# One split step ahead of the block change, accumulating transfers a unit earlier, and two more dummy groups at entry

## The chip, the cores and the metric

The kernel runs on one core of a Trainium2 chip. The time is that of the device in microseconds (us) of one execution of the whole program; lower is better. The engines of the core are PE (TensorE, matmuls), DVE (VectorE), ACT (ScalarE), POOL (GpSimd) and SP (SyncE, which here only issues transfers). Each runs its own queue in order and waits on semaphores.

## What is computed

One layer of an encoder over 1024 tokens of width 1024 (f32), cut to what matters here:

```python
h = _rmsnorm(x, norm_mix_g[l])
proj = h @ w_in[l]                      # q, k, v of three attention branches, forget logits, gates
...
o_a = _diff_attention(...)              # 4 heads x 2 maps, chunk-causal
o_b = _chunk_band_attention(...)        # 8 heads, band of 9 chunks
o_c = _forgetting_attention(...)        # 8 heads, causal, cumulative log-forget bias
merged = (g[:, :, 0] * (o_a @ w_br_a[l])
          + g[:, :, 1] * (o_b @ w_br_b[l])
          + g[:, :, 2] * (o_c @ w_br_c[l]))
x = x + merged @ w_out[l]
h = _rmsnorm(x, norm_ffn_g[l])
gt, up = jnp.split(h @ w_gate_up[l], 2, axis=-1)
x = x + (jax.nn.silu(gt) * up) @ w_down[l]
```

and a final RMSNorm.

## The kernel before

**Precision.** Each f32 operand of a matmul is split into a high and a low part (ACT copies the high part, DVE or POOL subtracts it to get the low one), and a product is three matmuls: hi by hi, hi by lo, lo by hi. In the trace these are lines L220, L221, L222 (`three_passes`) and L1390, L1391, L1392 (`out_step`).

**Blocks.** The program has four blocks in a row, each with its own code for all five engines: `block_norm`, `block_attention`, `block_merge` and `block_ffn`. At the end of a block all engines meet; none starts the next one until the last has come.

**Entry (`block_norm`).** x is loaded in eight tiles of 128 tokens. DVE and ACT square, normalize and scale them, PE turns 128x128 pieces of them (`turn_block`, L535), ACT and DVE take h_hi and h_lo out of PSUM. After the first half's turns PE makes small table products (`cut`, L554), the forget gate's logits (`forget`, L565, L567), the turns of the second half, and from then on the first projections (`project`, L220 to L222). Their weights come as slabs: SP loads w_raw, ACT makes w_hi (L388), POOL makes w_lo in four parts (L355), and the projection waits part by part. `keep_busy(n)` (L582) issues n matmuls of the identity by itself, whose results nobody reads; they stand between waits of PE for the norm's statistics.

**Attention (`block_attention`).** Twelve units, 0 to 11, each a pair of heads or a head of a branch; units 0 to 3 are branch A, 4 to 7 branch B, 8 to 11 branch C. On PE, ACT and DVE branch A and branch B are a hardware loop each, with two iterations of two units: units (0, 1), (2, 3), and (4, 5), (6, 7). So there is a jump back in the code between units 1 and 2 and between units 5 and 6. Branch C is written out, and so are all units on POOL and SP. While unit u's attention runs, PE makes the projections of unit u + 1, from slabs 3u + 3, 3u + 4 and 3u + 5 (`piece`, 8 pieces of 6 matmuls per slab). Slabs have two buffers. ACT makes w_hi (L920), and POOL makes w_lo (`split_lo`, L852); PE waits for it at the slab's first piece (`w_split`). POOL's order in its unit u is: slabs 3u + 4 and 3u + 5, a mask for the bias of the next unit, slab 3u + 6. In units 0, 1 and 2 it also makes sums of blocks of h for later (`make_sum`, L871, L883, L886); the last, of unit 2, stands behind slab 12 and ahead of slab 13. SP's unit 3 begins with the store of that sum, the store of unit 2's heads and the load of the next bias.

**Weight sums of the output projection.** `merged @ w_out` is made with seven products in place of eight (Strassen's scheme on halves), for which sums of blocks of w_out are needed: T1, T3, T2, T4. At the end of unit 1, SP copies four blocks of w_out to DRAM (`OUT_BEGINS`, L820), and POOL adds to them by transfers that accumulate (`add_out`, L897), each sum in two transfers of 512 KB. `OUT_ADDED_AT` says at the end of which unit of POOL's queue which sums are made.

**The output projection's steps.** A product has four steps (k), a step is 12 matmuls (`out_step` for four tiles of tokens), and its operands stand in a ring of eight slots. The operands of the first four steps (`OUT_EARLY`) are split by ACT (L1752, L1754) and DVE (L1900) during the last branch products of `block_merge`, and PE runs these steps at that block's end. Steps 4 to 27 are split in `block_ffn` (ACT L2341, L2345; DVE L2578 for a sum, L2549 and L2552 for the low parts), where PE waits for each (`out_low`). DVE takes the first product out of PSUM after `out_begun`.

Of the kernel before, what the change touches and what calls it, by code (L numbers as in the profile page):

```python
# [63 lines left out]
A_VEC = A_SPAN + P - 1  # L64
B_VEC = B_SPAN + P - 1
EARLY_UNITS = 2
OUT_RING, OUT_EARLY = 8, 4
PLAIN_BANKS, PLAIN_EARLY = (5, 7), 2
LOW_K = 2
LOW_ROW = 32  # L70
KH = KT // 2
# [154 lines left out]
def block_norm(nc, ps, keep, scratch, x_tiles, norm_mix_g, w_in_k, b_forget, diff_lambda, diff_subln_g,  # L226
               t5_table, b_rel_table, norm_ffn_g, t5_onehot, rel_onehot):
    h_hi, h_lo = keep["h_hi"], keep["h_lo"]
    with ExitStack() as ctx:  # L229
# [28 lines left out]
        mean_done, root_done, rstd_done = sem("mean_done"), sem("root_done"), sem("rstd_done")  # L258
# [267 lines left out]
        def _(pe):  # L526
# [6 lines left out]
            def turn_block(g, j):  # L533
                half, k = divmod(g, KT)
                return nc.tensor.transpose(turn_bank(g)[:, j * P:(j + 1) * P],  # L535
                                           x_all[:, 4 * half + j, k * P:(k + 1) * P], ident[:, :])
# [42 lines left out]
            def keep_busy(times):  # L579

                for _ in range(times):
                    nc.tensor.transpose(bank(ps, FORGET_BANK, P), ident[:, :], ident[:, :])  # L582
# [4 lines left out]
            keep_busy(12)  # L587
            pe.wait_ge(squared_act, 2)
            keep_busy(9)
            pe.wait_ge(scaled, 2)  # L590
            for j in range(2):
                for g in range(4):
                    turn_block(g, j)
            pe.wait_ge(scaled_act, 1)
            for g in range(4):
                turn_block(g, 2)
# [10 lines left out]
            for j, (by_dve, by_act) in enumerate(((4, 1), (5, 1), (6, 1), (6, 2))):  # L607
                pe.wait_ge(scaled, by_dve)
                pe.wait_ge(scaled_act, by_act)
                for g in range(KT, KT + 4):  # L610
                    last = turn_block(g, j)
# [37 lines left out]
def block_attention(nc, ps, keep, scratch, w_in_k, w_out):  # L649
    h_hi, h_lo, ident = keep["h_hi"], keep["h_lo"], keep["ident_r"][:, :].bitcast(F32)  # L650
    with ExitStack() as ctx:
# [94 lines left out]
        OUT_T1, OUT_T3, OUT_T2, OUT_T4 = range(4)  # L746
        OUT_BEGINS = ((0, 0), (0, 1), (0, 0), (1, 0))
        OUT_BEGUN_AT = 1
        OUT_ADDED_AT = {3: (OUT_T1, OUT_T3), 5: (OUT_T2,), 7: (OUT_T4,)}
        out_sums, out_sums_made = scratch["out_sums"], keep["out_sums_made"]  # L750

        block = ctx.enter_context(nc.Block())
# [630 lines left out]
def out_step(nc, ps, keep, n, t):  # L1383

    p, k = divmod(n, KH)
    a, w = keep["out"]["ring"][n % OUT_RING]
    rows = slice(t * P, (t + 1) * P)
    out = bank(ps, (4, 0)[p % 2] + t)
    first, last, onto = k == 0 and p in (0, 1, 5), k == KH - 1, p in (2, 3, 4, 6)
    nc.tensor.matmul(out, a[:, 0, rows], w[:, 0, :], start=first, stop=False, skip_group_check=onto)  # L1390
    nc.tensor.matmul(out, a[:, 0, rows], w[:, 1, :], start=False, stop=False, skip_group_check=onto)  # L1391
    return nc.tensor.matmul(out, a[:, 1, rows], w[:, 0, :], start=False, stop=last, skip_group_check=onto)  # L1392
# [11 lines left out]
def block_merge(nc, ps, keep, scratch, merged, x_tiles, w_in_k, w_br, w_out):  # L1404
# [4 lines left out]
    with ExitStack() as ctx:  # L1409
# [493 lines left out]
        def _(pe):  # L1903
# [58 lines left out]
                pair(f)  # L1962
            for q in range(TILES):
                branch(q)
            for n in range(OUT_EARLY):
                pe.wait_ge(out_low, 2 * n + 2)
                for t in range(TT // 2):
                    last = out_step(nc, ps, keep, n, t)
            last.then_inc(keep["out_begun"], 1)

def block_ffn(nc, ps, keep, scratch, merged, x_tiles, w_out, w_gate_up, w_down, final_norm_g, out):
# [6 lines left out]
    with ExitStack() as ctx:  # L1980
# [908 lines left out]
        def _(pe):  # L2889
# [55 lines left out]
                        last = nc.tensor.transpose(turn_bank(g)[:, j * P:(j + 1) * P], normed[:, j, k * P:(k + 1) * P], ident[:, :])  # L2945
                    last.then_inc(turned, 1)

            for p in range(OUT_PRODUCTS):
                if p >= 2:
                    pe.wait_ge(out_taken, 4 * (p - 1))  # L2950
                by_tile = range(KH - TILE_STEPS, KH) if p >= OUT_PRODUCTS - 2 else ()
                for k in range(0 if p else OUT_EARLY, KH):
                    if k in by_tile:
                        continue
                    n = KH * p + k
                    pe.wait_ge(out_low, out_lows(n))
                    for t in range(4):
                        last = out_step(nc, ps, keep, n, t)
                    last.then_inc(out_stepped, 1)
                for t in range(4 if by_tile else 0):  # L2960
                    for k in by_tile:
                        pe.wait_ge(out_low, out_lows(KH * p + k))
                        last = out_step(nc, ps, keep, KH * p + k, t)
                    last.then_inc(out_tile, 1)
# [88 lines left out]
```

## Time and profile before

| | us |
|---|---|
| median of 3 runs | 1841.39 (1836.36 to 1843.25) |
| the profiled execution | 1841.46 |
| its span, first to last instruction | 1839.6 |
| PE busy | 1815.4 (99%) |
| DVE busy | 1248.5 (68%) |
| ACT busy | 899.2 (49%) |
| POOL busy | 355.8 (19%) |

Times in the rows below are counted from the start of the span. PE's busy time holds matmuls whose ends are modelled, so that neighbours overlap; the distance from start to start is what a matmul costs. In brackets behind an instruction stands how long its engine was idle before it and what ended that; "issue" there means that the profile shows nothing it waited for. "PEclk" is the granted clock of PE as a share of full speed: 1.00 is 2.4 GHz, 0.50 is 1.2 GHz.

### The profile page before, as it was taken

How to read it: one execution, taken by the hardware profiler on the slowest of the kernel's cores; microseconds unless marked ns; L12 is line 12 of the kernel's file. 1: busy time of each engine (PE TensorE's matmuls, PEld its weight loads, DVE VectorE, ACT ScalarE, POOL GpSimd, SP SyncE). 2: the span in 40 equal slices, each digit the busy share in tenths (PEclk: the TensorE clock that was granted, in tenths of full speed). 3: DMA queues.
4: the chain of work that ended last, by engine and by line, in shares of the span. 5: the costliest groups of instructions: out<-in, count | busy, mean ns of one | idle time of the engine just before them, and what ended most of it. 6: DMA issues, size and time to landing. Idle time of an engine off the chain costs nothing. (4 is left out here: it accounts for less than half of the span.)

```text
span 1839.6 us, 26070 instructions
## 1 busy us (share of the span) xinstructions
PE 1815.4 (99%) x9031; PEld 1527.0 (83%) x9031; DVE 1248.5 (68%) x2374; ACT 899.2 (49%) x1742; POOL 355.8 (19%) x350
## 2 busy tenths in 40 slices
PE   8999999999999999999999999999999999999998
PEld 5888888887888888888888887888888888888886
DVE  4467666666667866686655777887766876776675
ACT  5555656666666766654333223653232333344444
POOL 2346343111120111013320000002323223200011
PEclk8999999999999999999999999999999999999999
DMA  7436336132332223153326573135656576469522
GB/s 238 141 107 192 94 94 129 38 79 74 91 96 65 58 81 115 61 174 116 114 99 229 181 245 133 58 115 174 226 172 217 183 236 233 147 251 400 195 84 92
DMA packets 195945, 268.01 MB, mean 146 GB/s; under 512 B 9988, under 2 KB 132996, under 8 KB 191864
## 3 DMA queue, kind: packets, MB, share of 16 engines
q1 hardware_dynamic: 191944, 262.07, 43.2%
q0 software_dynamic: 1664, 4.19, 1.6%
q8 instruction: 63, 1.03, 0.2%
q10 hardware_dynamic: 2224, 0.30, 0.1%
q14 instruction: 50, 0.41, 0.1%
HBM read 187.82 MB, written 80.02 MB: 146 GB/s over the span
## 5 line engine op out<-in xcount | busy, mean ns | idle before, releaser
L220 PE MATMUL ps<-h_hi,w_hi 128*128 128x512 f32 x888 | 362.0, 408 | 1.7 <-PEq L229 0.4
L222 PE MATMUL ps<-h_hi,w_lo 128*128 128x512 f32 x888 | 347.6, 391 | 0.0
L221 PE MATMUL ps<-h_lo,w_hi 128*128 128x512 f32 x888 | 347.4, 391 | 0.0
L852 POOL TENSOR_TENSOR w_lo<-w_raw,w_hi 128x256 fp32r<-128x256 f32 x148 | 109.3, 779 | 480.1 <-ACT w_hi L920 480.1
L222 PEld LDWEIGHTS ps<-h_hi,w_lo 128*128 128x128 f32 x888 | 167.0, 188 | 37.2
L220 PEld LDWEIGHTS ps<-h_hi,w_hi 128*128 128x128 f32 x888 | 167.7, 189 | 34.7 <-DVE q_stack L1059 2.0
L221 PEld LDWEIGHTS ps<-h_lo,w_hi 128*128 128x128 f32 x888 | 167.8, 189 | 29.0
L1088 DVE CUSTOM_DVE_ANT_0 probs_bc<-ps,bias 128x640 f32<-128x640 f32 (+7 forms) x128 | 90.5, 707 | 81.1 <-PE ps L1244 32.0
L2283 POOL TENSOR_TENSOR bias<-w_raw 128x512 f32<-128x512 f32 x19 | 26.5, 1393 | 517.2 <-DMA w_raw<-in_w_gate_up 517.2
L220 PE MATMUL ps<-down_ring_w,down_ring_a 128*128 128x512 f32 x308 | 119.8, 389 | 0.0
L221 PE MATMUL ps<-down_ring_w,down_ring_a 128*128 128x512 f32 x308 | 119.8, 389 | 0.0
L222 PE MATMUL ps<-down_ring_w,down_ring_a 128*128 128x512 f32 x308 | 119.8, 389 | 0.0
L975 ACT ACTIVATE probs_tb_hi<-ps 128x384 fp32r<-128x384 f32 (+2 forms) x192 | 82.0, 462 | 55.9 <-PE ps L1270 53.9
L1109 DVE TENSOR_TENSOR probs_tb_lo<-ps,probs_tb_hi 128x384 fp32r<-128x384 f32 (+2 forms) x192 | 93.4, 514 | 15.3 <-ACT probs_tb_hi L975 14.4
L2404 ACT ACTIVATE w_hi<-bias 128x512 fp32r<-128x512 f32 x60 | 37.9, 633 | 130.0 <-POOL bias L2283 88.2
L1241 PE MATMUL ps<-k_stack,q_stack 128*128 128x320 f32 (+5 forms) x288 | 97.1, 341 | 0.7 <-DVE neg_max L1088 0.7
L1242 PE MATMUL ps<-k_stack,q_stack 128*128 128x320 f32 (+5 forms) x288 | 94.7, 332 | 0.0
L220 PE MATMUL ps<-h_hi,w_lo 128*128 128x512 f32 x240 | 93.4, 389 | 0.0
L221 PE MATMUL ps<-h_lo,w_lo 128*128 128x512 f32 x240 | 93.4, 389 | 0.0
L2661 DVE TENSOR_TENSOR bias_half<-bias,w_hi 128x512 fp32r<-128x512 f32 x60 | 48.2, 831 | 52.8 <-POOL bias L2286 29.3
L1270 PE MATMUL ps<-ident_r,probs_bc 128*128 128x128 f32 x528 | 80.3, 276 | 3.1 <-ACT probs_bc L962 3.1
L2714 DVE TENSOR_TENSOR bias<-bias,ps 128x512 f32<-128x512 f32 x120 | 80.1, 681 | 3.4 <-PE ps L222 2.7
(365 smaller groups left out, 4465.9 us busy)
## 6 DMA issues: line engine op xcount, KB each, us to landing
w_raw<-in_w_in SPq DMA_DIRECT2D x50, 512.0 KB, 5.5
w_raw<-in_w_gate_up SPq DMA_DIRECT2D x44, 512.0 KB, 4.0
k_stack<-k_stack SPq DMA_DIRECT2D x24, 512.0 KB, 5.4
gate_in<-gates_scratch SPq DMA_DIRECT2D x24, 512.0 KB, 3.8
down_rows<-in_w_down SPq DMA_DIRECT2D x11, 1024.0 KB, 7.0
hidden_scratch<-hidden_stage SPq DMA_DIRECT2D x22, 512.0 KB, 4.8
weight_sums_scratch<-weight_sums SPq DMA_DIRECT2D x11, 1024.0 KB, 4.9
gates_scratch<-gate_sigmoid SPq DMA_DIRECT2D x21, 512.0 KB, 3.4
```

Of the source, the lines that this page charges most:

```text
L220: nc.tensor.matmul(out, w_hi, x_hi, start=first, stop=False)
L221: nc.tensor.matmul(out, w_hi, x_lo, start=False, stop=False)
L222: return nc.tensor.matmul(out, w_lo, x_hi, start=False, stop=last)
L852: last = nc.gpsimd.tensor_tensor(w_lo[part], w_raw[part], w_hi[part].bitcast(F32), ALU.subtract)
L975: nc.scalar.activation(turned_place(ptb_hi, b, i, m, tile, size), turn_bank[lc % 2][:, 0:size * P].rearrange("p (t q) -> p t q", q=P), ACT ...
L1088: nc.vector.tensor_tensor_reduce(out=row_view(probs_of(b, s)[:, 0:n * P], n), in0=scores_view(s, n), in1=row_view(window, n), scale=-1.0, ...
L1109: nc.vector.tensor_tensor(turned_place(ptb_lo, b, i, m, tile, size), turn_bank[lc % 2][:, 0:size * P].rearrange("p (t q) -> p t q", q=P), ...
L1241: nc.tensor.matmul(dst, q, k_st[:, par, 2 * m, keys], start=True, stop=False)
L1242: last_one = nc.tensor.matmul(dst, q, k_st[:, par, 2 * m + 1, keys], start=False, stop=not diagonal)
L1270: last = nc.tensor.transpose(turn_bank[lc % 2][:, x * P:(x + 1) * P], src[:, tile * P:(tile + 1) * P], ident[:, :])
L2661: nc.vector.tensor_tensor(c_lo[n], raw[n], c_hi[n].bitcast(F32), ALU.subtract).then_inc(low, 1)
L2714: nc.vector.tensor_tensor(dst, a, bank(ps, BANK_OF[p]), ALU.add).then_inc(joined, 1)
```

## The change

Three things are changed.

1. Of the four steps that PE ran ahead of the last block change one stays there (`OUT_FIRST` = 1). The other three open PE's part of `block_ffn`. They are still split in `block_merge`, and `out_begun` is counted after them.
2. The adding transfers move one unit earlier in POOL's queue: T1 and T3 from the end of unit 3 to the end of unit 2, T2 from 5 to 4, T4 from 7 to 6. These are ends of the first unit of an iteration of PE's, ACT's and DVE's loops, where they were ends of the second.
3. PE gets two more groups of dummy matmuls at entry: 8 after the wait for the first mean, and 9 between the turns of the first two tiles and those of the third.

```diff
-OUT_RING, OUT_EARLY = 8, 4
+OUT_RING, OUT_EARLY, OUT_FIRST = 8, 4, 1
...
             keep_busy(9)
+            pe.wait_ge(mean_done, 1)
+            keep_busy(8)
             pe.wait_ge(scaled, 2)
             for j in range(2):
                 for g in range(4):
                     turn_block(g, j)
+            keep_busy(9)
             pe.wait_ge(scaled_act, 1)
...
-        OUT_ADDED_AT = {3: (OUT_T1, OUT_T3), 5: (OUT_T2,), 7: (OUT_T4,)}
+        OUT_ADDED_AT = {2: (OUT_T1, OUT_T3), 4: (OUT_T2,), 6: (OUT_T4,)}
...
-            for n in range(OUT_EARLY):
+            for n in range(OUT_FIRST):
                 pe.wait_ge(out_low, 2 * n + 2)
                 for t in range(TT // 2):
-                    last = out_step(nc, ps, keep, n, t)
-            last.then_inc(keep["out_begun"], 1)
+                    out_step(nc, ps, keep, n, t)
...
-            for p in range(OUT_PRODUCTS):
+            for n in range(OUT_FIRST, OUT_EARLY):
+                for t in range(4):
+                    last = out_step(nc, ps, keep, n, t)
+            last.then_inc(keep["out_begun"], 1)
+            for p in range(1, OUT_PRODUCTS):
                 if p >= 2:
                     pe.wait_ge(out_taken, 4 * (p - 1))
                 by_tile = range(KH - TILE_STEPS, KH) if p >= OUT_PRODUCTS - 2 else ()
-                for k in range(0 if p else OUT_EARLY, KH):
+                for k in range(KH):
```

The order of instructions on POOL from the end of its unit 2 on, before: the sums (L871), then slab 13 and slab 14 (L852), the mask, slab 15, and only then the four transfers.

```order
L871 TENSOR_TENSOR gate_sum_stage<-gate_sum_stage,h_lo 128x512 [waits t_sums] x8
L852 TENSOR_TENSOR w_lo<-w_raw,w_hi 128x256 [waits w_hi_done]
L852 TENSOR_TENSOR w_lo<-w_raw,w_hi 128x256 x3
L852 TENSOR_TENSOR w_lo<-w_raw,w_hi 128x256 [waits w_hi_done,w_split]
L852 TENSOR_TENSOR w_lo<-w_raw,w_hi 128x256 x3
L842 MEMSET bias 64x2x64 [waits bias_loaded0,bias_stored,w_split]
L843 MEMSET bias 64x2x64
L852 TENSOR_TENSOR w_lo<-w_raw,w_hi 128x256 [waits w_hi_done,bias_masked,bias_cut]
L852 TENSOR_TENSOR w_lo<-w_raw,w_hi 128x256 x3
L897 DMA out_sums_scratch<-in_w_out 128x2x512 [waits first_heads_loaded,w_split]
L897 DMA out_sums_scratch<-in_w_out 128x2x512
```

The same place on POOL now (lines are three higher: L874, L900 and L855 were L871, L897 and L852):

```order
L874 TENSOR_TENSOR gate_sum_stage<-gate_sum_stage,h_lo 128x512 [waits t_sums] x8
L900 DMA out_sums_scratch<-in_w_out 128x2x512 [waits first_heads_loaded]
L900 DMA out_sums_scratch<-in_w_out 128x2x512
L900 DMA out_sums_scratch<-in_w_out 128x2x512 [waits first_heads_loaded]
L900 DMA out_sums_scratch<-in_w_out 128x2x512
L855 TENSOR_TENSOR w_lo<-w_raw,w_hi 128x256 [waits w_hi_done]
L855 TENSOR_TENSOR w_lo<-w_raw,w_hi 128x256 x3
```

The four transfers of T1 and T3 moved from behind slab 15 to ahead of slab 13.

PE's queue at the entry, before and now, from the dummies after the wait for ACT's squares to the turns of the third tile:

```order
L582 MATMUL ps<-ident 128x128 [waits squared_act]
L582 MATMUL ps<-ident 128x128 x8
L535 MATMUL ps<-ident,x_all 128x128 [waits x_scaled]
L535 MATMUL ps<-ident,x_all 128x128 x7
L535 MATMUL ps<-ident,x_all 128x128 [waits x_scaled_act]
```

```order
L582 MATMUL ps<-ident 128x128 [waits squared_act]
L582 MATMUL ps<-ident 128x128 x8
L582 MATMUL ps<-ident 128x128 [waits mean_done]
L582 MATMUL ps<-ident 128x128 x7
L535 MATMUL ps<-ident,x_all 128x128 [waits x_scaled]
L535 MATMUL ps<-ident,x_all 128x128 x7
L582 MATMUL ps<-ident 128x128 x9
```

Eight dummies came in ahead of the first turns, nine between the turns of two tiles. Of the output projection's steps the last branch product is now followed by 12 matmuls of `out_step` before PE leaves the block, where it was 48.

## Rows read from the trace of the kernel before

**Rows 1.** PE's waits over the span: us in total, times, longest; the first entry.
```profile
PE ps L1270 <- ACT probs_bc L962: 3.1, 1, 3.1
```
**Rows 2.** PE's timeline into unit 6: start us, us, instruction, [idle before, releaser].
```profile
417.52 0.33 PE L1241 MATMUL ps<-k_stack,q_stack 128*128 128x128 f32 x1 [0.72 <-DVE neg_max L1088]
...
421.07 0.47 PE L1270 MATMUL ps<-ident_r,probs_bc 128*128 128x128 f32 x1 [3.12 <-ACT probs_bc L962]
...
421.77 0.63 PE L221 MATMUL ps<-h_lo,w_hi 128*128 128x512 f32 x1
422.19 0.63 PE L222 MATMUL ps<-h_hi,w_lo 128*128 128x512 f32 x1
```
**Rows 3.** DVE's timeline: its first instruction of unit 2 and of unit 6.
```profile
187.04 0.29 DVE L1088 CUSTOM_DVE_ANT_0 probs_a<-ps,bias 128x128 f32<-128x128 f32 x1 [0.44 <-issue]
...
417.16 0.29 DVE L1088 CUSTOM_DVE_ANT_0 probs_bc<-ps,bias 128x128 f32<-128x128 f32 x1 [6.37 <-issue]
```
**Rows 4.** PE's timeline at two block changes: into block_attention, and into block_ffn.
```profile
61.17 0.47 PE L220 MATMUL ps<-h_hi,w_hi 128*128 128x512 f32 x1 [0.45 <-PEq L229]
...
1111.56 0.39 PE L1390 MATMUL ps<-out_ring_w,out_ring_a 128*128 128x512 f32 x1
...
1125.66 0.50 PE L1390 MATMUL ps<-out_ring_w,out_ring_a 128*128 128x512 f32 x1 [3.06 <-DVE out_ring_w L2552]
```
**Rows 5.** PE's timeline at the entry: dummies (L582), turns (L535), first projection (L220).
```profile
2.42 5.38 PE L582 MATMUL ps<-ident 128*128 128x128 f32 x24 [2.42 <-POOL ident L339]
8.31 2.52 PE L582 MATMUL ps<-ident 128*128 128x128 f32 x21 [0.52 <-DVE ssq L455]
12.55 1.53 PE L535 MATMUL ps<-ident,x_all 128*128 128x128 f32 x12 [1.71 <-DVE x_all L468]
14.79 0.66 PE L535 MATMUL ps<-ident,x_all 128*128 128x128 f32 x4 [0.72 <-DVE x_all L468]
16.83 3.29 PE L535 MATMUL ps<-ident,x_all 128*128 128x128 f32 x16 [1.38 <-DVE h_lo L474]
...
31.85 0.47 PE L220 MATMUL ps<-h_hi,w_hi 128*128 128x512 f32 x1
```
**Rows 6.** Windows: length, busy (x count) of PE, PEld, DVE, ACT, POOL; PEclk, DMA share, GB/s.
```profile
18.00:19.00 1.00, 1.00 (x6) 0.85 (x5) 1.00 (x3) 1.00 (x3) 1.00 (x3) 0.50 1.04 359
28.00:29.00 1.00, 1.00 (x5) 0.45 (x4) 0.00 (x0) 0.00 (x0) 1.00 (x3) 0.91 0.00 0
```
**Rows 7.** POOL's timeline at the entry: the four parts of the first slab's w_lo.
```profile
27.54 2.83 POOL L355 TENSOR_TENSOR w_lo<-w_raw,w_hi 128x256 fp32r<-128x256 f32 x4 [7.01 <-ACT w_hi L388]
```
**Rows 8.** POOL's timeline: end of unit 2, slab 13, transfers of unit 3, slab 16.
```profile
231.27 11.06 POOL L871 TENSOR_TENSOR gate_sum_stage<-gate_sum_stage,h_lo 128x512 f32<-128x512 f32 x8
250.42 2.84 POOL L852 TENSOR_TENSOR w_lo<-w_raw,w_hi 128x256 fp32r<-128x256 f32 x4 [8.09 <-ACT w_hi L920]
...
281.17 1.33 POOL L897 DMA_DIRECT2D out_sums_scratch<-in_w_out  x1 [0.32 <-POOL w_lo L852]
289.00 1.19 POOL L897 DMA_DIRECT2D out_sums_scratch<-in_w_out  x1 [6.50 <-issue]
...
304.99 3.26 POOL L852 TENSOR_TENSOR w_lo<-w_raw,w_hi 128x256 fp32r<-128x256 f32 x4
```
**Rows 9.** PE's timeline: the first matmul on slab 13.
```profile
254.26 0.40 PE L220 MATMUL ps<-h_hi,w_hi 128*128 128x512 f32 x1
```
**Rows 10.** ACT's timeline: w_hi of slab 16.
```profile
302.69 1.04 ACT L920 ACTIVATE w_hi<-w_raw 128x1024 fp32r<-128x1024 f32 x1
```
**Rows 11.** POOL's timeline: slab 19's split, T2's second transfer, T4's two.
```profile
360.41 2.89 POOL L852 TENSOR_TENSOR w_lo<-w_raw,w_hi 128x256 fp32r<-128x256 f32 x4 [16.67 <-ACT w_hi L920]
...
408.73 0.80 POOL L897 DMA_DIRECT2D out_sums_scratch<-out_sums_scratch  x1 [7.05 <-issue]
...
519.81 1.68 POOL L897 DMA_DIRECT2D out_sums_scratch<-out_sums_scratch  x2 [0.30 <-POOL w_lo L852]
```
**Rows 12.** Source line L897, all eight adding transfers: issue to landing.
```profile
DMA to landing us min/median/max: 6.7/7.6/9.6
```

## The prediction

> **What bounds the kernel now.** I read the waits of TensorE (PE) first: over the whole span the first and longest entry of its list is 3.1 us in all [rows 1]. PE is the bound nearly everywhere, so an edit can gain only where PE itself is seen waiting or slowed, and whatever delays PE anywhere else goes straight into the time. Then I read PE's timeline at each place that the change touches, and at each the engine that PE waits for.
>
> Three places give something back. The first is the step from unit 5 to unit 6, where the engines' code jumps back from the end of an iteration. PE waits 0.72 and 3.12 us there, and the matmuls that follow stand 0.42 us apart, where they stand 0.23 us apart elsewhere [rows 2]. Behind it DVE sits 6.37 us with no wait that the profile shows, before its first instruction of unit 6; at the other jump, into unit 2, that is 0.44 us [rows 3]. The second is the change to the last block: 48 matmuls of the split steps run from 1111.56, then PE is idle 3.06 us [rows 4]. The third is the entry: PE idles 1.71, 0.72 and 1.38 us between the turns of x [rows 5], and then the granted clock is 0.50 (1.2 GHz of 2.4), with 0.91 as the mean of the microsecond in which it comes back [rows 6].
>
> **Split steps.** Four steps, 48 matmuls, end at 1122.60 (1125.66 less the gap of 3.06), so a matmul takes 11.04 / 48 = 0.23 us. With one step ahead of the change, PE reaches it 36 x 0.23 = 8.3 us earlier; DVE and ACT, which have no work left there, start splitting step 4 then, while PE runs the other 36 matmuls in the new block. The gap held the block change and that first split in a row; the 8.3 us of matmuls now cover the split, and what is left is what another block change shows, 0.45 us [rows 4]. Gain 3.06 - 0.45 = 2.6 us, at least 2.0 if code of the new block comes late, at most 3.0. The first take of a product on DVE now waits for the third of the moved steps; it is due about then anyway and PE is not waiting for it.
>
> **Dummy groups at entry.** A dummy at full clock takes 2.52 / 21 = 0.12 us [rows 5]. Eight fit into the idle 1.71 us (0.96). The nine after the first eight turns take 1.1 us and have only 0.72 us of idle to fill, so the turns of the fourth tile, and with them ACT's and DVE's first h pieces, come about 0.3 us later. If the clock now stays up, the turns, table products and forget product from 16.83 to 31.85 shorten by up to half of the 10 us at half clock. But the projection at 31.85 cannot start before the first w_lo part of its slab, 27.54 + 2.83/4 = 28.3 [rows 7], with the 0.3 us 28.6: gain at most 3.2 us. Idle time is left all the same (about 0.7 us before the first turn, 1.4 us before the fifth group), so the clock may still fall, at the same time or later. Ends -3.2 and +0.3; I take -1.8, a little past the middle, because the idle times ahead of the fall are what is filled.
>
> **The adds, where they leave.** T2's adds no longer run at the jump into unit 6. POOL issued the second of them at 408.73 [rows 11], DVE's last instruction of unit 5 ended at 410.8, and the adds take 6.7 to 9.6 us to land [rows 12], so they were in flight for most or all of DVE's 6.37 us; at the jump into unit 2 no add was in flight. I take the whole stall as gone: 0.72 + 3.12 + six matmuls x 0.2 = 5.0 us. The other end is 0, if the jump alone costs it. The Trainium skill, Runtime: NRT & Kernel Launch, section Instruction fetch mechanics, says that a taken branch out of the loaded pages forces a fetch by DMA before execution goes on. By that rule a part of the 6.37 us would stay; the 0.44 us of the other jump speaks for little, and no row separates the two.
>
> **The adds, where they arrive.** T1 and T3 are four DMAs on POOL's own queue. In unit 3 the first was issued at 281.17, and the slab split behind them began at 304.99, 23.8 us on, although ACT had its w_hi ready at 303.73 [rows 8, 10]. POOL was held: each of these DMAs went out only when the one ahead had landed (idle 6.50 us before the second; three of the four show such an idle time). That cost nothing there, because after slab 15 POOL has nothing else until slab 16. At the end of unit 2 it has: the gate sums end at 231.27 + 11.06 = 242.33, and POOL's next slab split runs at 250.42 to 253.26, for slab 13, whose first matmul PE issues at 254.26 [rows 8, 9]. The slack is 1.0 us. With the adds ahead: 242.33 + 0.33 + 23.8 = 266.5, + 2.84 for the split = 269.3, against 254.26. **PE stalls 15.1 us**, with all that is queued behind it; ACT and DVE run dry, and PE has no slack to make it up. As unit 3 begins SP also issues a store of gate sums, a store of heads and a bias load, so the first add lands later; the slowest add took 9.6 us against a middle one of 7.6 [rows 12]. I take 1.2 us for that, ends 0 and 2.0: a stall of 16.3. After it the clock is down: at the jump into unit 6 that cost 1.2 us, and at the start 24 dummies took 5.38 us instead of 2.9 [rows 5], 2.5 us. I take 1.9. Together +18.2 us (16.3 to 19.6).
>
> T2 at the end of unit 4 and T4 at the end of unit 6 cost nothing: there POOL is held some 8.7 us (0.80 and the 7.05 idle before it, and the first add's own issue) and 1.7 us, inside a pause of 16.67 us that POOL has before the next slab's w_hi (one of two such pauses is shown) [rows 11].
>
> The Trainium skill, DMA: Bandwidth & Descriptors, section Rules for kernel authors, advises to issue a DMA early and wait late, since its fixed cost then overlaps. By it T1 and T3 a unit earlier would be free on POOL, and the sum would lose its 18.2 us. The rows differ: the issuing engine itself stood idle until each landing.
>
> **Sum.** The profiled execution took 1841.46 us (span 1839.6), the median of the runs is 1841.39, so the two are one number. 1841.5 - 2.6 - 1.8 - 5.0 + 18.2 = **1850.3 us**, +0.48%. Its ends: 1841.5 + 16.3 - 3.0 - 3.2 - 5.0 = 1846.6, and 1841.5 + 19.6 - 2.0 + 0.3 - 0 = 1859.4.
>
> **Rivals.**
> (1) POOL is not held. The waits between adds stand under "issue", which names no releaser, and T4's two adds went out within 1.68 us [rows 11]. If what holds them is not the DMA ahead but something of unit 3, the four go out in some 5 us, slab 13 is split in time, and the sum loses its 18.2 us: 1832.1, or 1830.7 with the whole entry gain. Against it: four of five pairs waited, each until just after a landing (281.17 + 7.6 = 288.8, next at 289.00), and the DMAs and their order are the same after the change. Chance 0.17. This ends on the fast side.
> (2) The jump keeps its stall. DVE's 6.37 us is the fetch behind the heads store and the bias load that SP issues at the same moment; those stay. Then those 5.0 us are not gained: 1855.3, which decides for slower as soon as more than a tenth of the stall stays. For it: the jump into unit 2, which went well, is that of another loop with a shorter body. Against it: SP issues the same two transfers there. Chance 0.18.
> (3) The clock at entry. It stays up (1848.9) or falls as before (1852.4); both are inside the range, about even, and counted in the chances of the forecast and of rival 2.
> (4) The change does what it says with the stall smaller: the waits between adds shorten, since DMA is quiet while PE stands. Two of them shorter by 6 us each would give 1838. Chance 0.05.
> The forecast, a stall of some 16 us with the jump cured, has 0.60.
>
> **How the numbers follow.** A difference of 0.5%, 9.2 us, is about what a measurement of this kernel can tell from no change. The forecast lies at that edge (1850.6): of its 0.60 I count 0.33 as within and 0.27 as slower; rival 2 adds 0.15 to slower and 0.03 to within, rival 4 0.05 to within; rival 1 lies at the other edge (1832.2) and gives 0.12 to faster and 0.05 to within. Faster 0.12, within 0.46, slower 0.42. The range runs from 1838, rival 4, to 1860, the high end; it leaves out rival 1, 0.17. The likeliest case alone: 1846 to 1857.
>
> **What would show it.** Right: a PE wait of 15 to 18 us for POOL's w_lo at about 254, the four adds at 242 to 266 some 7 to 8 us apart; no wait above 1 us at the jump into unit 6 (about 428), DVE's gap before it under 2 us; 36 split-step matmuls after a gap of about 0.4 us at the last block change; in the entry fewer microseconds at clock 0.50 between 18 and 28, and the first projection at 29 to 31 instead of 31.85. Wrong: adds back to back at 242, or PE passing slab 13 without a wait; a DVE gap of 6 us at the jump with no add in flight; a wait for out_ring_w after the block change.

## The result and the profile after

| | before | now |
|---|---|---|
| median of 6 runs, us | 1842.27 (1836.36 to 1843.92) | 1853.01 (1851.97 to 1854.48) |
| the profiled execution, us | 1841.46 | 1852.82 |
| its span, us | 1839.6 | 1851.0 |

The ratio is 1.0066, with a 95% interval from 1.0049 to 1.0082: slower by 0.66%, 11.4 us between the two profiled executions. Two executions further down, one of the kernel before at 2255.78 us and one of the changed kernel with its old transfers at 6477.95 us, count as slow and are left out of every median, range and ratio.

PE's waits over the span, the kernel now (us in total, times, longest). The first entry answers to [rows 1]; the longest wait went from 3.1 to 20.2 us.

```profile
PE ps L220 <- POOL w_lo L855: 20.2, 1, 20.2
PE ps L582 <- POOL ident L339: 2.4, 1, 2.4
PE ps L1273 <- DVE probs_a L1138: 1.8, 4, 0.6
```

**Where the 11.4 us come from.** The same instruction is looked up in both traces; what changes between two such places happened between them.

| place | before | now | difference | step |
|---|---|---|---|---|
| PE's first matmul of `block_attention` | 61.17 | 57.37 | -3.80 | entry, -3.80 |
| PE, first L1273 group after 176 us (L1270 before) | 179.95 | 176.94 | -3.01 | one DVE instruction of unit 0, +0.79 |
| ACT's first o_low (L987, before L984) after slab 13's first matmul | 257.52 | 276.50 | +18.98 | slab 13, +21.99 |
| ACT's first probs_tb_hi of 128x256 after the jump into unit 6 (L978, before L975) | 427.44 | 441.55 | +14.11 | jump, -4.87 |
| PE's first split step (L1393) | 1111.56 | 1125.74 | +14.18 | +0.07 |
| PE's fifth split step | 1125.66 | 1137.20 | +11.54 | block change, -2.64 |
| end of the span | 1839.6 | 1851.0 | +11.4 | -0.14 |

**Slab 13.** PE's timeline, the kernel now, with the wait and the start after it; it answers to [rows 9].

```profile
251.07 0.34 PE L1245 MATMUL ps<-k_stack,q_stack 128*128 128x384 f32 x1
271.61 0.80 PE L220 MATMUL ps<-h_hi,w_hi 128*128 128x512 f32 x1 [20.20 <-POOL w_lo L855]
272.20 0.63 PE L221 MATMUL ps<-h_lo,w_hi 128*128 128x512 f32 x1
272.63 0.63 PE L222 MATMUL ps<-h_hi,w_lo 128*128 128x512 f32 x1
...
275.06 0.39 PE L222 MATMUL ps<-h_hi,w_lo 128*128 128x512 f32 x1
275.29 0.39 PE L220 MATMUL ps<-h_hi,w_hi 128*128 128x512 f32 x1
```

The first matmuls stand 0.43 us apart and come back to 0.23 at 275.06. The window over them, with the columns of [rows 6], shows half clock:

```profile
271.60:274.70 3.10, 3.09 (x7) 2.48 (x8) 0.00 (x0) 0.00 (x0) 2.99 (x5) 0.50 0.81 115
```

POOL's timeline of the same stretch; it answers to [rows 8].

```profile
228.27 11.07 POOL L874 TENSOR_TENSOR gate_sum_stage<-gate_sum_stage,h_lo 128x512 f32<-128x512 f32 x8
239.28 1.29 POOL L900 DMA_DIRECT2D out_sums_scratch<-in_w_out  x1
251.69 1.19 POOL L900 DMA_DIRECT2D out_sums_scratch<-in_w_out  x1 [11.12 <-issue]
259.31 1.14 POOL L900 DMA_DIRECT2D out_sums_scratch<-in_w_out  x1 [6.43 <-issue]
267.63 1.15 POOL L900 DMA_DIRECT2D out_sums_scratch<-in_w_out  x1 [7.18 <-issue]
268.36 6.07 POOL L855 TENSOR_TENSOR w_lo<-w_raw,w_hi 128x256 fp32r<-128x256 f32 x8
```

From the first transfer to the split POOL is held 29.08 us (268.36 - 239.28), where it was 23.82 in unit 3 before [rows 8]. Of the 5.3 us more, 4.6 lie behind the first transfer: 12.41 us to the second, against 7.83. It landed 12.1 us after its issue; the summary of line L900 (formerly L897) answers to [rows 12]:

```profile
DMA to landing us min/median/max: 6.7/8.1/12.1
```

SP's queue beside it:

```profile
239.36 0.34 SPq L781 DMA_DIRECT2D gate_sums_scratch<-gate_sum_stage  x1
239.75 0.44 SPq L793 DMA_DIRECT2D heads_a_scratch<-heads_out  x1
240.23 1.18 SPq L777 DMA_DIRECT2D bias<-bias_b_scratch  x1
```

**The jump into unit 6.** DVE's and PE's first idle times there ([rows 2, 3]):

```profile
432.73 0.29 DVE L1091 CUSTOM_DVE_ANT_0 probs_bc<-ps,bias 128x128 f32<-128x128 f32 x1 [2.98 <-issue]
```

```profile
436.64 0.33 PE L1273 MATMUL ps<-ident_r,probs_bc 128*128 128x128 f32 x1 [0.71 <-ACT probs_bc L965]
436.72 0.48 PE L220 MATMUL ps<-h_hi,w_hi 128*128 128x512 f32 x1
437.04 0.39 PE L221 MATMUL ps<-h_lo,w_hi 128*128 128x512 f32 x1
```

DVE's 6.37 us are 2.98 now; of PE's 0.72 and 3.12 us one wait of 0.71 is left, and the matmuls behind it are at full speed.

The profile names nothing that DVE waited for, but its list of data movement has a queue q14 of the kind "instruction", and there one packet of 8 KB falls into DVE's idle time. The line of that queue (packets, MB, share), in the idle time before (window 410.8 to 417.1 us) and now (429.8 to 432.7):

```profile
q14 instruction: 1, 0.01, 0.3%
```

```profile
q14 instruction: 1, 0.01, 0.8%
```

Before, the packet began about 4 us after DVE fell idle (at 414.8), now 0.7 us after (at 430.4), and both times DVE resumed 2.3 us behind its beginning. The list does not say for which engine it is. At the jump into unit 2, where DVE idled 0.44 us, the kernel before has no such packet between 184 and 190 us.

**The block change.** PE's timeline between the first and the second split step, answering to [rows 4]: 0.30 us idle in place of 3.06, and the releaser is PE's own sequencer.

```profile
1128.92 0.47 PE L1393 MATMUL ps<-out_ring_w,out_ring_a 128*128 128x512 f32 x1 [0.30 <-PEq L1412]
```

**The entry.** PE's timeline, answering to [rows 5], and two windows, answering to [rows 6]:

```profile
8.35 3.38 PE L582 MATMUL ps<-ident 128*128 128x128 f32 x29 [1.75 <-DVE ssq L455]
12.64 1.09 PE L535 MATMUL ps<-ident,x_all 128*128 128x128 f32 x8 [0.90 <-DVE x_all L468]
13.57 1.15 PE L582 MATMUL ps<-ident 128*128 128x128 f32 x9
...
28.01 0.49 PE L220 MATMUL ps<-h_hi,w_hi 128*128 128x512 f32 x1
```

```profile
18.00:19.00 1.00, 1.00 (x8) 0.52 (x7) 1.00 (x3) 1.00 (x3) 1.00 (x3) 1.00 1.04 345
28.00:29.00 1.00, 1.00 (x6) 0.86 (x5) 0.39 (x1) 1.00 (x2) 1.00 (x2) 1.00 0.00 0
```

The clock stayed at 1.00, and the first projection started 3.84 us earlier. POOL began the first w_lo at 27.23 (27.54 before, [rows 7]), so that its first part was ready at 27.23 + 2.82 / 4 = 27.9.

**One instruction.** In DVE's timeline at the end of unit 0 the same instruction took 1.28 us before and 2.44 now, and PE waited 0.58 us for it:

```profile
117.06 2.44 DVE L1138 SCALAR_TENSOR_TENSOR probs_a<-probs_a,ratio 128x1024 f32<-128x1024 f32 x1
```

### The profile page after: what moved, and what is told of

Read it like the earlier page. It is cut to its first block and busy times, and to the rows that moved or that the text cites. A ratio compares the mean times of both kernels' runs of the same rounds, so it can differ in the third digit from the quotient of the medians.

```text
span 1851.0 us, 26104 instructions
## 1 busy us (share of the span) xinstructions
PE 1812.1 (98%) x9048; PEld 1526.7 (82%) x9048; DVE 1255.8 (68%) x2374; ACT 898.7 (49%) x1742; POOL 357.9 (19%) x350
## 5 line engine op out<-in xcount | busy, mean ns | idle before, releaser
L220 PE MATMUL ps<-h_hi,w_hi 128*128 128x512 f32 x888 | 362.1, 408 | 21.9 <-POOL w_lo L855 20.2
L220 PEld LDWEIGHTS ps<-h_hi,w_hi 128*128 128x128 f32 x888 | 167.6, 189 | 55.3 <-POOL w_lo L855 20.5
L855 POOL TENSOR_TENSOR w_lo<-w_raw,w_hi 128x256 fp32r<-128x256 f32 x148 | 109.3, 780 | 492.8 <-ACT w_hi L923 492.7
L220 PE MATMUL ps<-down_ring_w,down_ring_a 128*128 128x512 f32 x308 | 119.8, 389 | 0.0
L978 ACT ACTIVATE probs_tb_hi<-ps 128x384 fp32r<-128x384 f32 (+2 forms) x192 | 81.9, 461 | 54.5 <-PE ps L1273 52.5
L1091 DVE CUSTOM_DVE_ANT_0 probs_a<-ps,bias 128x128 f32<-128x128 f32 (+7 forms) x64 | 48.4, 757 | 66.4 <-PE ps L1245 41.4
L220 PE MATMUL ps<-h_hi,w_lo 128*128 128x512 f32 x240 | 93.4, 389 | 0.0
L1273 PE MATMUL ps<-ident_r,probs_bc 128*128 128x128 f32 x528 | 80.1, 275 | 0.7 <-ACT probs_bc L965 0.7
```

The lines of the kernel that those rows point to most:

```text
L220: nc.tensor.matmul(out, w_hi, x_hi, start=first, stop=False)
L855: last = nc.gpsimd.tensor_tensor(w_lo[part], w_raw[part], w_hi[part].bitcast(F32), ALU.subtract)
L978: nc.scalar.activation(turned_place(ptb_hi, b, i, m, tile, size), turn_bank[lc % 2][:, 0:size * P].rearrange("p (t q) -> p t q", q=P), ACT ...
L1091: nc.vector.tensor_tensor_reduce(out=row_view(probs_of(b, s)[:, 0:n * P], n), in0=scores_view(s, n), in1=row_view(window, n), scale=-1.0, ...
L1273: last = nc.tensor.transpose(turn_bank[lc % 2][:, x * P:(x + 1) * P], src[:, tile * P:(tile + 1) * P], ident[:, :])
```

## Experiments

### The changed kernel without the early T1 and T3

```diff
-        OUT_ADDED_AT = {2: (OUT_T1, OUT_T3), 4: (OUT_T2,), 6: (OUT_T4,)}
+        OUT_ADDED_AT = {3: (OUT_T1, OUT_T3), 4: (OUT_T2,), 6: (OUT_T4,)}
```

> The changed kernel with T1 and T3 put back to the end of unit 3; T2 stays at unit 4, T4 at unit 6, the split steps and the dummies as changed. Theory (POOL, held by T1's and T3's four transfers ahead of slab 13, makes PE wait 20.2 us there and restart at half clock): the wait of 20.2 us is gone and nothing takes its place; of the 11.4 us by which the changed kernel is longer, 22.0 go: about 1831.5 us, ratio to the kernel before 0.994. Rival (most of the stall is the loads and stores of unit 3 colliding, T1 and T3 only add to it): a wait for w_lo of 4 us or more stays at slab 13 or turns up at slab 16, 1836 us or more.

Measured: 1832.75 us (1830.06 to 1835.45), ratio 0.9953 (0.9939 to 0.9967). The wait of 20.2 us at slab 13 is gone, which settles what made the change slow. In the profiled execution, the slowest of the five at 1835.45, a wait stands at slab 16, where the rival had put one of 4 us or more and the theory none. PE's timeline, then POOL's:

```profile
309.54 0.50 PE L220 MATMUL ps<-h_hi,w_hi 128*128 128x512 f32 x1 [2.75 <-POOL w_lo L855]
```

```profile
294.23 1.14 POOL L900 DMA_DIRECT2D out_sums_scratch<-in_w_out  x1 [6.30 <-issue]
305.56 1.15 POOL L900 DMA_DIRECT2D out_sums_scratch<-in_w_out  x1 [10.18 <-issue]
```

The third transfer held POOL 11.33 us, and the split came to 306.28. So four transfers at the end of unit 3 are not free in every execution, as they had looked in the trace of before.

### The transfers alone, and everything but the transfers

The kernel before with `OUT_ADDED_AT` of the change and nothing else:

> The kernel before with the transfers moved as in the change (units 2, 4, 6) and nothing else. Theory: stall at slab 13 about 17 us plus 3 (PE comes to it 3 us later than in the changed kernel, since the entry is not quicker, but POOL comes later by the same), so again 20.2 us and 1.8 for the clock, less 4.9 at the jump from unit 5 to 6: +17 us, about 1859 us, ratio 1.0093. Rival (the first transfer's landing of 12.1 us was bad luck of one execution): stall of 15 to 16 us, 1855.

Measured: 1858.64 us (1857.31 to 1861.31), ratio 1.0095 (1.0078 to 1.0111), a wait of 19.6 us at slab 13 and a first transfer that held POOL 12.60 us. The slow first transfer is no accident of one execution.

The changed kernel with `OUT_ADDED_AT` of before:

> The changed kernel with all transfers where the kernel before has them (units 3, 5, 7): only the split steps and the dummies are changed. Theory: entry -3.8, block change -2.8 to -3.2, and the stall of 5 us at the jump from unit 5 to unit 6 is back as in the kernel before (PE waits of 0.7 and 3.1 us): about 1835.5 us, ratio 0.9963. Rival (the jump's stall went with the shifted time, not with T2's transfers): 1831 us and no PE wait above 1 us there.

Measured: 1836.62 us (1834.06 to 1841.06, nine runs), ratio 0.9981 (0.9969 to 0.9994), the profiled execution at 1834.4. With T2's second transfer back at 404.67, DVE idles and PE waits at the jump into unit 6 as before:

```profile
412.66 0.29 DVE L1091 CUSTOM_DVE_ANT_0 probs_bc<-ps,bias 128x128 f32<-128x128 f32 x1 [5.75 <-issue]
```

```profile
416.57 0.32 PE L1273 MATMUL ps<-ident_r,probs_bc 128*128 128x128 f32 x1 [3.11 <-ACT probs_bc L965]
```

The gain by the medians is 4.5 us (the kernel before beside it had 1841.12) where 5.8 were expected; the profiled execution agrees with the expectation (1835.5). The kernel's runs lie 7 us apart, and the wait at slab 16 of the run above, which comes in some executions, is of about that size; that it is what sets these runs apart is not shown.

### T2 alone, and a quiet jump

The kernel before with T2 moved from 5 to 4:

> The kernel before with T2's two transfers moved from the end of unit 5 to the end of unit 4 and nothing else. Theory (T2's transfers in flight make the engines' code come late after the jump into unit 6): DVE's idle time before its first instruction of unit 6 falls from 6.37 to about 3 us, PE waits 0.7 us in place of 3.8 with matmuls at 0.23 us, -4.9 us: 1837.4, ratio 0.9973. Rival (the jump itself costs it, or the heads store and the bias load): 6 us and 1842.3 as before.

Measured: 1838.34 us, ratio 0.9980 (0.9969 to 0.9992), 1835.97 for the profiled execution. DVE's idle time at the jump is 3.00 us, PE's wait 0.74. So it is T2's transfers in flight that cost PE the rest of the stall there, and not the moment at which PE arrives. The packet of instructions fits that: where the transfers are in flight, it comes later. In all fourteen traces one falls into DVE's idle time at this jump, and DVE resumes 2.3 to 2.9 us after it begins. With T2's transfers at the end of unit 5 (five traces) the packet began 2.9 to 4.1 us after DVE fell idle and DVE idled 5.3 to 6.4 us; with T2 a unit earlier (nine traces) it began about 0.7 us after, and DVE idled 3.0 to 3.2 us.

This trace also holds something at the last block change, which is that of the kernel before here. PE's timeline:

```profile
1118.55 0.50 PE L1390 MATMUL ps<-out_ring_w,out_ring_a 128*128 128x512 f32 x1 [3.06 <-DVE out_ring_w L2552]
...
1119.34 0.63 PE L1390 MATMUL ps<-out_ring_w,out_ring_a 128*128 128x512 f32 x1
1119.77 0.63 PE L1391 MATMUL ps<-out_ring_w,out_ring_a 128*128 128x512 f32 x1
```

After the 3.06 us the clock fell, though it had not in the trace of before; between the fifth split step and 1122.76 PE lost 1.6 us more. Of the five profiled executions that have this gap (before, the transfers alone, T2 alone, and the two with one dummy group below) the clock fell in three.

The first experiment's kernel with SP's store of heads and bias load held back past the jump:

```diff
+                if unit == 2 * UPB - 2:
+                    sp.wait_ge(scores_ready, STEPS * unit + 3)
                 if unit >= 1:
                     store_heads(unit - 1)
```

> The changed kernel with T1 and T3 back at unit 3 and, in addition, SP's store of unit 5's heads and its load of unit 7's bias put behind the third score of unit 6, so that neither is in flight at the jump from unit 5 to unit 6. Theory (every transfer in flight at the jump makes the engines' code come later; the 2.98 us that DVE still idles there in the changed kernel are due to these two): DVE's idle time falls to about 0.5 us, as at the jump from 1 to 2, and PE's last 0.7 us there go. Rival (2.98 us is what this jump costs by itself): DVE idles 2.9 to 3.0 us as before.

DVE's and SP's timelines:

```profile
415.71 0.29 DVE L1093 CUSTOM_DVE_ANT_0 probs_bc<-ps,bias 128x128 f32<-128x128 f32 x1 [3.09 <-issue]
```

```profile
418.82 0.34 SPq L797 DMA_DIRECT2D heads_bc_scratch<-heads_out  x1
```

The two transfers went out 3 us after DVE had resumed, and DVE idled as long as with them. The theory falls: about 3 us are this jump's own price on DVE, with its packet of instructions in them, and PE sees 0.7 of them. The stall before was this price and T2's transfers on top.

### What holds POOL

The changed kernel with T1's and T3's transfers ahead of unit 2's gate sums:

> The changed kernel with T1's and T3's transfers of unit 2 put ahead of the gate sums of that unit instead of behind them. They then go out from about 222 us, and SP's store of gate sums, store of heads and bias load, which wait for those sums, come after them. Theory (the first transfer took 12.1 us to land because SP's three transfers and the adds were in flight together): the second goes out 7.5 to 8.5 us after the first, as the others do, instead of 12.4. Rival (the first transfer into a new sum is slow by itself or by the slab loads): 12 us again. PE's wait at slab 13 grows in either case, by about 13 us (17 us of sums less 4), since the sums stand behind the transfers and ahead of slab 13 too, or by less if it is the sums' store that PE needs: 1850 to 1870 us.

POOL's timeline, and PE's at slab 13:

```profile
221.80 1.33 POOL L900 DMA_DIRECT2D out_sums_scratch<-in_w_out  x1 [0.32 <-POOL w_lo L855]
230.60 1.19 POOL L900 DMA_DIRECT2D out_sums_scratch<-in_w_out  x1 [7.47 <-issue]
```

```profile
265.06 0.80 PE L220 MATMUL ps<-h_hi,w_hi 128*128 128x512 f32 x1 [14.53 <-POOL w_lo L855]
```

Without SP's three transfers beside it the first one held POOL 8.80 us instead of 12.41. PE's wait became shorter by 5.7 us, not longer by 13. That part of the expectation was miscounted: sums and transfers stand ahead of slab 13 in either order. Of the 5.7 us, 3.7 are the shorter hold (from the first transfer to what stands behind the four, 25.36 us instead of 29.08), and some 2 are the gate sums, which took 14.7 us here instead of 16.9; why they were quicker was not tried. 1846.49 us in one run, below the 1850 to 1870 expected.

This run also moves the transfers to another time, so by itself it doesn't prove that SP's transfers were the cause, but the other traces bear the collision out. At the end of unit 3 POOL issues T3's first transfer (the third) shortly ahead of SP's store of heads. Where SP came 0.87 to 1.58 us later, in five executions, POOL was held 8.3 to 8.6 us; where it came 0.33 to 0.71 us later, in three, 11.3 to 12.3 us, and in these three PE waited 2.75 to 3.4 us for slab 16. At the end of unit 2 SP always came within 0.1 us of the first transfer, since both follow the same sums.

Each transfer cut in two of 256 KB:

```diff
-                for part in (slice(0, KH // 2), slice(KH // 2, KH)):
-                    nc.gpsimd.dma_start(out_sums[n][:, part, :], src[:, part, :], accum_op=ALU.add).then_inc(out_sums_made, 16)
+                for part in range(KH):
+                    nc.gpsimd.dma_start(out_sums[n][:, part:part + 1, :], src[:, part:part + 1, :], accum_op=ALU.add).then_inc(out_sums_made, 16)
```

> The changed kernel with each accumulating transfer cut in two of 256 KB, 16 in all. Theory (a transfer goes out only when the one ahead has landed): seven waits between T1's and T3's eight transfers at unit 2, each some 4 us, POOL held 27 to 30 us in all and PE's wait at slab 13 again about 20 us. Rival (POOL is held by a limited room for what it has put out and not yet landed, which happens to be about one transfer of 512 KB): two of the small ones go out without a wait, then one per landing of about 4 us; held 24 to 26 us, PE's wait 16 to 18 us. In that case the last transfers also leave their landing uncovered by POOL.

```profile
238.52 2.63 POOL L900 DMA_DIRECT2D out_sums_scratch<-in_w_out  x3
251.65 2.50 POOL L900 DMA_DIRECT2D out_sums_scratch<-in_w_out  x3 [10.51 <-issue]
263.62 0.81 POOL L900 DMA_DIRECT2D out_sums_scratch<-in_w_out  x1 [9.46 <-issue]
267.92 0.84 POOL L900 DMA_DIRECT2D out_sums_scratch<-in_w_out  x1 [3.48 <-issue]
268.47 5.92 POOL L855 TENSOR_TENSOR w_lo<-w_raw,w_hi 128x256 fp32r<-128x256 f32 x8
```

Neither pattern came: three small ones went out together, twice, then one and one. "Goes out only when the one ahead has landed" is not the rule, then; several can be on their way, and one that is held goes out 0.2 to 0.3 us after the last of those ahead has landed. The reading that offers itself is a limited room for what has not landed, but it is not one fixed amount: at T2 of the same run the second small transfer was held 4.11 us behind a single one. The hold in all is the same, 268.47 - 238.52 = 29.95 us against 29.08, and so is PE's wait (20.9). What counts is the time that 2 MB take to land, and smaller pieces don't shorten it.

The Trainium skill, Perfetto Trace Analysis, section DMA Instruction — SWDGE (GPSIMD), says that GpSimd's cores write the descriptors of such a transfer themselves and that these can be more than the descriptor buffer holds; the three that go together and the fourth that doesn't agree with it. How the room is counted stays open, and so does why T4's two transfers of 512 KB went out together in all twelve executions in which they were the seventh and eighth, while as the fifth and sixth, in the last experiment below, the second was held 5.88 us.

The changed kernel with T1 at unit 2 and T3 at unit 3:

> The changed kernel with only T1's two transfers at the end of unit 2; T3's stand at the end of unit 3. Theory (PE's wait at slab 13 is POOL's hold less a slack, term by term): first transfer at 239.3, second 12.4 us later, the split starts 0.7 us after that and takes 2.9: slab 13 ready at 255.3 where PE wants it at 251.2, a wait of 4 us, a fifth of 20.2 for half of the transfers, and 1841.5 - 3.8 - 4.9 - 3.2 + 0.8 + 4 + up to 1.5 for the clock: about 1836 us. Rival (the wait grows with the transfers in proportion): about 10 us.

PE waited 4.84 us at slab 13 (POOL held 12.93 us by the first transfer), and the one run took 1837.27 us. Half of the transfers gave a quarter of the wait: the wait is the hold less a slack, as the prediction had it, and the sum works with the right landing time (255.3 was expected for slab 13, and PE started on it at 255.14).

### The entry and the split steps, each alone

The 8 dummies after the first mean, alone on the kernel before:

> The kernel before with one change: the 8 dummies after the wait for the first mean. In seven profiled executions with both groups the granted clock stayed at 1.00 from 17 to 29 us and the first activation after the entry's turns stood 3.9 to 4.1 us earlier; of three without them two were at 0.50 until about 27 us and one (the kernel with T2 moved) only until about 20. Theory (the 1.71 us of idle ahead of the first turn, which this group cuts to about 0.9, is what lets the clock fall): clock 1.00 throughout and the first projection at about 28 us. Rival (the idle 0.72 and 1.38 us behind the turns count as well, or instead): clock 0.50 for some of 17 to 28 us, first projection at 29 to 32.

The 9 dummies between the turns, alone:

> The kernel before with one change: the 9 dummies between the turns of the first two tiles and of the third. Theory (the first idle time is the cause): the clock falls as in the kernel before, 0.50 in 18 to 19 us, first projection at 29 to 32. Rival (this group suffices): clock 1.00 throughout, first projection at about 28.

The moved split steps, alone:

> The kernel before with one change: three of the four early split steps moved behind the block change. Theory: PE's wait of 3.06 us for out_ring_w is gone, 0.3 to 0.45 us are left, and nothing after it waits for the moved steps: -2.7 to -3.2 us between the last step ahead of the block change and the fifth step, about 1839 us. Rival (the first takes of the product on DVE come later and PE pays for it further on): the gain is smaller than 2 us by the 30th us of the new block.

The window at 18 us, with the granted clock as the third number from the end, for the first group alone, the second alone and the split steps alone (no added dummies):

```profile
18.00:19.00 1.00, 1.00 (x7) 0.66 (x7) 1.00 (x3) 1.00 (x3) 1.00 (x3) 1.00 1.01 360
```

```profile
18.00:19.00 1.00, 1.00 (x8) 0.76 (x8) 1.00 (x2) 1.00 (x4) 1.00 (x2) 1.00 1.15 347
```

```profile
18.00:19.00 1.00, 1.00 (x8) 0.76 (x8) 1.00 (x2) 1.00 (x4) 1.00 (x2) 1.00 1.15 346
```

The clock stayed up in all three, in the kernel without any added dummies too, whose first projection came at 27.67. Of the other three kernels without added dummies, the kernel before and the transfers alone were at 0.50 from 18 to 27 us, and T2 alone was at 0.50 at 18 us but at 0.88 as the mean of the microsecond from 20 us. With both groups the clock stayed up in all eight profiled executions, the changed kernel's included, and with one group in both. That speaks for the dummies but doesn't settle it: the three kernels of this section ran on one chip together and all stayed up, so neither group can be given the credit. What it does show is that the 3.8 us of the entry are in part a throw of the dice in the trace of before.

One run each took 1835.78, 1843.90 and 1834.43 us, the kernel before beside them 1839.55. The slow one of the three has the 3.4 us wait at slab 16 and a fallen clock after the last block change. With the split steps moved, alone as in the changed kernel, the wait for out_ring_w is 0.30 us, 2.8 us are gained over the block change, and no wait follows that the kernel before doesn't have. Most of what remains of that run's 7 us below the trace of before is the clock at entry, which this edit doesn't touch.

### A version that beats both

One sum at a time, T3 first; T2 waits for T3 alone, T4 for T3 and T2:

```diff
-        OUT_ADDED_AT = {2: (OUT_T1, OUT_T3), 4: (OUT_T2,), 6: (OUT_T4,)}
+        OUT_ADDED_AT = {3: (OUT_T3,), 4: (OUT_T2,), 6: (OUT_T4,), 7: (OUT_T1,)}
...
-                    pool.wait_ge(out_sums_made, 32 * {OUT_T2: 2, OUT_T4: 3}[n])
+                    pool.wait_ge(out_sums_made, 32 * {OUT_T2: 1, OUT_T4: 2}[n])
```

> The changed kernel with one sum per unit of POOL's queue: T3 at the end of unit 3, T2 of 4, T4 of 6, T1 of 7 (T2 waits for T3 alone, T4 for T3 and T2). In the profiled execution with T1 and T3 both at unit 3, POOL came to slab 16 at 306.28 and PE waited 2.75 us for it. Theory (POOL is held for about 8 us per transfer, so two transfers fit ahead of every slab split there and four don't always): no wait for w_lo anywhere, POOL splits slab 16 as soon as ACT has w_hi; about 1830 us, ratio 0.994. Rival (the 2.75 us are not due to the adds, or T1's transfers at the change from unit 7 to 8 cost as much as T2's did at the jump from 5 to 6): 1832.5 us or more, with a wait of 2 us or more at unit 3 or at unit 8.

Measured: 1830.88 us (1830.61 to 1834.48, six runs), ratio 0.9941 (0.9929 to 0.9953). POOL's timeline at the end of unit 3:

```profile
286.38 1.19 POOL L900 DMA_DIRECT2D out_sums_scratch<-in_w_out  x1 [6.86 <-issue]
300.82 2.88 POOL L855 TENSOR_TENSOR w_lo<-w_raw,w_hi 128x256 fp32r<-128x256 f32 x4 [13.26 <-ACT w_hi L923]
```

POOL now waits for ACT at slab 16 and not for a transfer, PE waits for w_lo nowhere in the attention, and the change from unit 7 to unit 8 costs nothing.

## Why the prediction was right or wrong

1850.3 us was forecast and 1853.0 measured, inside the range of 1838 to 1860. The direction and the path that carries it were right, but that the total came so near is partly luck: two terms lie outside the ends given for them, with opposite signs. The prediction also held a difference within 0.5% to be a little likelier (0.46) than a slower kernel (0.42), and 0.66% slower was measured. Step by step, against the profiled execution:

| step | forecast | ends | measured |
|---|---|---|---|
| split steps | -2.6 | -3.0 to -2.0 | -2.64 |
| dummies at entry | -1.8 | -3.2 to +0.3 | -3.80 |
| jump into unit 6 | -5.0 | -5.0 to 0 | -4.87 |
| slab 13 with restart | +18.2 | +16.3 to +19.6 | +21.99 |
| not in the sum | | | +0.79 |

**Right: POOL is held by T1 and T3, and PE with it.** This step carries the sign. The rows that it rested on, idle times without a named releaser ahead of each transfer, behaved the same in the new place, and rival 1 (POOL is not held) is gone. Taking T1 and T3 away from that place gave back the 20.2 us. The advice to issue a transfer early and wait late, since its fixed cost then overlaps (the Trainium skill, DMA: Bandwidth & Descriptors, section Rules for kernel authors), therefore did not make these free.

**Wrong in size: "so the first add lands later", and "I take 1.2 us for that, ends 0 and 2.0".** The cause was named, SP's three transfers at the same moment, but it cost 4.6 us by the gap behind the first transfer (12.41 against 7.83), and the other gaps 0.7 more. The bound came from the slowest landing in the trace of before, 9.6 us, but that was T4's second transfer, which went out right behind T4's first; the nearest that trace comes to the collision is a store of heads 1.58 us behind the third transfer, which landed in 7.9 us. The stall was forecast at 16.3 us and was 20.2; the restart at 1.9, measured 21.99 - 20.20 = 1.8.

**Wrong in size: the entry.** The lower bound of -3.2 rested on turns that come 0.3 us later; the slab's w_lo came 0.3 us earlier instead. And -1.8 was a middle value between two outcomes of the clock, where each execution has one or the other. The experiments say that even the kernel before can show either.

**The jump: the right sum, the wrong split.** PE got back 4.87 of the 5.0 us. The prediction also said that DVE's gap would be under 2 us, and it is 2.98: the statement "I take the whole stall as gone" fails on DVE. The rule on taken branches (the Trainium skill, Runtime: NRT & Kernel Launch, section Instruction fetch mechanics), which had a part of the gap stay, agrees with the 3 us that stay with every data transfer moved away, and with the packet of instructions that falls into them at this jump and not at the one into unit 2. That the other jump needs none is seen, not explained. Rival 2 blamed the store of heads and the bias load; they cost nothing there.

**Right: the split steps**, in size and in what is left (0.30 us, forecast 0.45), and **T2 at unit 4 and T4 at unit 6**, which held POOL inside its pause: slab 19 was split at 379.30, after 7.12 us of waiting for ACT.

**Not foreseen:** the DVE instruction of 2.44 us, and that the kernel before is itself spread by chance: T1's and T3's place at the end of unit 3 costs 4.6 to 5.3 us with the restart of the clock in some executions (PE's waits of 2.75 to 3.4 us), the gap at the last block change 1.4 to 1.6 us in some, the entry up to 4 us in some. The jump varies too: in the run with the first dummy group alone PE's wait of 3.12 us was the same, but the clock did not fall behind it, and 2.1 us less were lost.

## What to carry to other kernels

A transfer issued by GpSimd is not off the path because nobody waits for its data: where several follow each other, each can keep GpSimd waiting until those ahead of it have landed (the last of a row held nothing here: the split began 0.7 us behind it). So look at what stands behind them in that queue and at its deadline. Price a landing that will meet other large transfers from one that did, or leave the upper end wide. And where the trace shows a clock that fell after a short idle time, ask whether it falls in every execution before booking the gain.

## What was not expected of the hardware

- Accumulating transfers of 512 KB from DRAM to DRAM held GpSimd 6.7 to 8.8 us each, and 11.3 to 12.9 us when SyncE issued its store of heads (or of gate sums) and a bias load, the first of them within 0.71 us behind. At 0.87 us or more behind, nothing was added. Why the order of these few tenths decides was not tried.
- Cut in halves they went out up to three at a time but took the same 29 to 30 us in all for 2 MB.
- At one jump back of a hardware loop DVE waits 3.0 us with one 8 KB packet of instructions in that time; with T2's accumulating transfers in flight that packet began 2.2 to 3.4 us later.
- DVE's last 128x1024 update of probs_a in a unit of branch A took either 1.28 or about 2.4 us, with 0.8 us of loss on PE for the long one of unit 0. At the end of unit 1 it was long in all fourteen traces, at the end of unit 0 in two (the changed kernel and the quiet jump), at the end of unit 2 in four, at the end of unit 3, where POOL makes no sums beside it, never. What decides was not tried.
- After 3.06 us of idle PE's clock was at half speed in some executions and not in others of the same code.
